# Narrower groups in a triangular inverse, and a router's norm computed inside the projection ahead of it

**Profile.** The page is one execution under the profiler, slowest core; times in us unless marked ns, Lnnn a source line. Parts: engine busy times, 40 slices in busy tenths (PEclk is TensorE's granted clock), DMA queues, the critical chain, the costliest instruction groups (busy, mean ns, idle before and its releaser), DMA issues. The chain is left out here.

```text
span 1701.1 us, 29858 instructions
## 1 busy us (share of the span) xinstructions
PE 1504.4 (88%) x12212; PEld 1250.1 (73%) x12212; DVE 997.1 (59%) x1515; ACT 673.6 (40%) x920; POOL 136.7 (8%) x249
## 2 busy tenths in 40 slices
PE   6978697999999989976447889999999999999996
PEld 6976385999999989846337767777777777777773
DVE  5645564576775468733654646666666665656653
ACT  4342333546443445401533324444444444444442
POOL 7000000001000001000100020000000010000000
PEclk9986699999999999969678889999999999999998
DMA  7422300445554746430232558888889889888880
GB/s 253 166 99 75 125 4 2 149 164 183 198 199 152 170 100 150 162 135 0 79 122 81 205 200 337 337 334 334 338 329 331 331 338 336 337 334 334 339 325 25
DMA packets 113224, 349.32 MB, mean 205 GB/s; under 512 B 9633, under 2 KB 33392, under 8 KB 96448
## 3 DMA queue, kind: packets, MB, share of 16 engines
q1 hardware_dynamic: 103184, 315.75, 51.8%
q0 software_dynamic: 8240, 27.40, 5.3%
q10 hardware_dynamic: 1664, 4.26, 0.7%
HBM read 345.15 MB, written 2.23 MB: 204 GB/s over the span
## 5 line engine op out<-in xcount | busy, mean ns | idle before, releaser
L2996 DVE TENSOR_TENSOR weights_lo<-raw_weights,weights_hi 128x2048 fp32r<-128x2048 f32 x99 | 223.8, 2288 | 82.5 <-ACT weights_hi L2900 82.5
L2900 ACT ACTIVATE weights_hi<-raw_weights 128x2048 fp32r<-128x2048 f32 x99 | 185.5, 1910 | 23.5 <-DMA raw_weights<-in_w_gate 19.8
L2702 PE MATMUL bank<-x_hi,weights_hi 128*128 128x256 f32 x544 | 154.8, 285 | 0.0
L2703 PE MATMUL bank<-x_lo,weights_hi 128*128 128x256 f32 x544 | 154.7, 284 | 0.0
L2704 PE MATMUL bank<-x_hi,weights_lo 128*128 128x256 f32 x544 | 154.7, 284 | 0.0
L411 PE MATMUL bank<-in_x_hi,in_w_hi 128*128 128x256 f32 (+2 forms) x456 | 133.3, 292 | 3.7 <-DVE in_w_lo L360 3.7
L411 PE MATMUL bank<-in_x_hi,in_w_lo 128*128 128x256 f32 (+2 forms) x456 | 131.7, 289 | 0.0
L411 PE MATMUL bank<-in_x_lo,in_w_hi 128*128 128x256 f32 (+2 forms) x456 | 131.4, 288 | 0.0
L2782 PE MATMUL bank<-raw_weights,gathered_pair 128*64 128x512 f32 x512 | 113.4, 595 | 0.0
L2702 PEld LDWEIGHTS bank<-x_hi,weights_hi 128*128 128x128 f32 x544 | 105.2, 193 | 2.3 <-issue 1.6
L1534 DVE TENSOR_TENSOR ffn_weights_lo<-weight_ring,ffn_weights_hi 128x2048 fp32r<-128x2048 f32 x33 | 75.6, 2292 | 53.4 <-ACT ffn_weights_hi L1529 53.4
(11 more groups left out here) (607 smaller groups left out, 3737.7 us busy)
## 6 DMA issues: line engine op xcount, KB each, us to landing
raw_weights<-in_w_gate SPq DMA_DIRECT2D x64, 1024.0 KB, 8.9
raw_weights<-in_w_up SPq DMA_DIRECT2D x64, 1024.0 KB, 9.0
raw_weights<-in_w_down SPq DMA_DIRECT2D x64, 1024.0 KB, 7.9
weight_ring<-in_w_in SPq DMA_DIRECT2D x17, 2048.0 KB, 9.2
mixer_memory<-in_w_ada SPq DMA_DIRECT2D x96, 256.0 KB, 3.9
weight_ring<-in_w_ffn_in SPq DMA_DIRECT2D x22, 1024.0 KB, 6.2
weight_ring<-in_w_ffn_out SPq DMA_DIRECT2D x5, 2048.0 KB, 7.7
weight_ring<-in_w_out SPq DMA_DIRECT2D x4, 2048.0 KB, 7.6
```

The lines of the kernel that those rows point to most:

```text
L2702: T.matmul(out_, hi[:, d, cut], x_hi[:, d, :], start=(d == 0), stop=False)
L2703: T.matmul(out_, hi[:, d, cut], x_lo[:, d, :], start=False, stop=False)
L2900: S.activation(w_hi[:, n % 4, :], raw_w[:, k % RAW, :], ACT.Copy).then_inc(s_hi.sem, 1)
L2996: V.tensor_tensor(w_lo[:, n % 4, :], raw_w[:, k % RAW, :], w_hi[:, n % 4, :].bitcast(F32), ALU.subtract).then_inc(s_lo.sem, 1)
```

**Timings so far.**

- median of 3 runs: 1706.25 us (1704.33 to 1706.89)
- profiled execution, its own time: 1702.79 us
- its span in the trace: 1701.1 us
- TensorE busy with matmuls: 1504.4 us, 88%
- VectorE busy: 997.1 us, 59%
- ScalarE busy: 673.6 us, 40%
- GpSimd busy: 136.7 us, 8%
- inverse of the delta rule: 746.8 to 798.5 us of the span
- last column block of the projection to the choice of experts: 917.1 to 940.0 us of the span

**Computes.**

```python
# the delta rule: a unit lower triangular system for each of 4 heads and 4 chunks of 64 tokens
L = jnp.where(strict, jnp.einsum('bhncd,bhnsd->bhncs', kb, kc) * decay, 0.0)
sol = lax.linalg.triangular_solve(L + jnp.eye(CHUNK, dtype=L.dtype), rhs,
                                  left_side=True, lower=True, unit_diagonal=True)
...
# the second block
x = x + g1[:, None] * token_mixer(h, ...)          # ends with the projection by w_out
h = rms_norm_2(x, norm2_w[l]) * (1.0 + sc2[:, None]) + sh2[:, None]
x = x + g2[:, None] * moe(h, ...)
...
# moe: the router
scores = jax.nn.sigmoid(xt @ w_router)             # 256 x 64
sel = scores + router_bias                         # then the 8 best experts of the 4 best groups
```

**Patch.** The inverse is called with four groups of two blocks in place of two groups of four, and its tiles are cut to the narrower width. The router's norm leaves its own stage: while the output projection runs, ScalarE squares each finished column block and GpSimd adds the squares up; TensorE sums the partitions in two matmuls behind the last block, and ScalarE's root and VectorE's reciprocal close that stage. Scaling and shifting move into the expert stage, block by block, and the logits' loop follows them with the column block outside and the token half inside, each half in a PSUM bank of its own. The loads of the router's weights and of the first expert pieces, and GpSimd's tables, move into the projection's stage. `place` is renamed `place_at` throughout (left out below).

```diff
-            shaped = lambda b: b[0:width, :].rearrange("p (a b) -> p a b", b=width)
+            shaped = lambda b: b[0:width, 0:per * width].rearrange("p (a b) -> p a b", b=width)
...
-                        s_lm.on(V.tensor_tensor(LM[0:width, i % 2], L[0:width, per * g:per * g + per, :],
+                        s_lm.on(V.tensor_tensor(LM[0:width, i % 2, 0:per], L[0:width, per * g:per * g + per, :],
...
-                        s_wc.on(S.activation(WW[0:width, i % 2], shaped(bank[i % 2]), ACT.Copy))
+                        s_wc.on(S.activation(WW[0:width, i % 2, 0:per], shaped(bank[i % 2]), ACT.Copy))
...
-        triangular_inverse(L2, X2, Tm2, LM2, WW2, P, 4, 2, range(1, 7))
+        triangular_inverse(L2, X2, Tm2, LM2, WW2, P, 2, 4, range(1, 7))
...
-        with nc.Block() as block:
-            @block.sync
-            def _(sp):
-                small_in.on(sp.dma_start(wr, a["w_router_2"][0].rearrange("(k p) e -> p k e", p=P)), 16)
-                for k in range(3):
-                    load_piece(sp, k)
...
-        rms_norm(xT, hB, lambda j: gain2[:, j:j + 1], lambda j: mod[:, 3 * KD + j:3 * KD + j + 1], T2, sq2, rs2)
+        def router_loads(sp):
+            done, by = slot_freed[W_OUT2 + 1]
+            sp.wait_ge(done.sem, by)
+            small_in.on(sp.dma_start(wr, a["w_router_2"][0].rearrange("(k p) e -> p k e", p=P)), 16)
+            for k in range(3):
+                load_piece(sp, k)
...
+        def router_tables(pool):
...
+            for j in range(1, KD - 1):
+                pool.wait_ge(s_sq3.sem, s_sq3.count(j + 1))
+                if j > 1:
+                    pool.wait_ge(s_acc3.sem, s_acc3.count(j - 1))
+                s_acc3.on(G.tensor_tensor(squares3[:, 0, :], squares3[:, 0, :], squares3[:, j, :], ALU.add))
+
+        def stream_squares(act, m):
+            if m == 0:
+                s_rs3.on(S.activation(rs3[:, 0:1], one_col, ACT.Sqrt))
+            act.wait_ge(dve_s.sem, mixed0 + m + 1)
+            s_sq3.on(S.activation(squares3[:, m, :], xT[:, m, :], ACT.Square))
+            if m == KD - 1:
+                act.wait_ge(s_sum3.sem, s_sum3.count(1))
+                act.wait_ge(s_rs3.sem, s_rs3.count(1))
+                s_rs3.on(S.activation(rs3, bank[0][:, 0:T2], ACT.Sqrt, bias=eps_rms, scale=1.0 / D))
+
+        def stream_sum(pe, m):
+            if m == KD - 1:
+                pe.wait_ge(s_acc3.sem, s_acc3.count(KD - 2))
+                T.matmul(bank[0][:, 0:T2], ones, squares3[:, 0, :], start=True, stop=False)
+                pe.wait_ge(s_sq3.sem, s_sq3.count(KD))
+                s_sum3.on(T.matmul(bank[0][:, 0:T2], ones, squares3[:, KD - 1, :], start=False, stop=True))
+
+        def stream_inverse(dve, m):
+            if m == KD - 1:
+                dve.wait_ge(s_rs3.sem, s_rs3.count(2))
+                s_rs3.on(V.reciprocal(rs3, rs3))
...
+                between={"sp": router_loads, "pool": router_tables, "pe": stream_sum, "act": stream_squares, "dve": stream_inverse})
...
-                for c in range(2):
-                    for k in range(KD):
-                        mm = T.matmul(bank[6][:, c * NE:c * NE + NE], hB[:, k, c * P:c * P + P], wr[:, k, :],
+                for k in range(KD):
+                    pe.wait_ge(s_hbs.sem, s_hbs.count(k + 1))
+                    for c in range(2):
+                        mm = T.matmul(bank[6 + c][:, 0:NE], hB[:, k, c * P:c * P + P], wr[:, k, :],
                                       start=(k == 0), stop=(k == KD - 1))
...
+                for j in range(KD):
+                    act.wait_ge(s_hb.sem, s_hb.count(j + 1))
+                    s_hbs.on(S.activation(hB[:, j, :], hB[:, j, :], ACT.Identity, bias=mod[:, 3 * KD + j:3 * KD + j + 1]))
                 split(0)
                 split(1)
                 act.wait_ge(s_logits.sem, 1)
-                S.activation(scores, bank[6][:, 0:2 * NE].rearrange("p (a b) -> p a b", b=NE), ACT.Sigmoid).then_inc(s_scores.sem, 1)
+                for c in range(2):
+                    S.activation(scores[:, c, :], bank[6 + c][:, 0:NE], ACT.Sigmoid).then_inc(s_scores.sem, 1)
...
+                for j in range(KD):
+                    s_hb.on(V.scalar_tensor_tensor(out=hB[:, j, :], in0=xT[:, j, :], scalar=gain2[:, j:j + 1], in1=rs3,
+                                                   op0=ALU.mult, op1=ALU.mult))
                 rest_of(0)
                 rest_of(1)
-                dve.wait_ge(s_scores.sem, 1)
+                dve.wait_ge(s_scores.sem, 2)
```

More of the change, by code:

```diff
@@ L124, in build, with place_at @@
         first_kept = arena.enter_context(nc.sbuf_tensor("mixer1_kept", [P, FIRST], F32))
-        def place(name, shape, at, dt=F32R):
+        def place_at(name, shape, at, dt=F32R):
             assert at % 8 == 0 and at + int(np.prod(shape[1:])) <= total
@@ L331, in _ @@
                     load_slots(sp, first_slot + n_slots + RING)
+                    if "sp" in between:
+                        between["sp"](sp)
                 @block.scalar
@@ L1479, in build @@
         arena.close()
-        f_hi = [place(f"ffn_weights_hi{i}", [P, PIECE], i * PIECE) for i in range(CUT)]
-        f_lo = [place(f"ffn_weights_lo{i}", [P, PIECE], (CUT + i) * PIECE) for i in range(CUT)]
+        f_hi = [place_at(f"ffn_weights_hi{i}", [P, PIECE], i * PIECE) for i in range(CUT)]
+        f_lo = [place_at(f"ffn_weights_lo{i}", [P, PIECE], (CUT + i) * PIECE) for i in range(CUT)]
         AT_X = -(-FIRST // 8) * 8
@@ L1484, in build @@
         AT_HID = AT_FMEM + 12 * T2
-        x_hi, x_lo = place("merge_x_hi", [P, 2 * KD, T2], AT_X), place("merge_x_lo", [P, 2 * KD, T2], AT_X + 2 * KD * T2)
-        fmem = place("ffn_memory", [P, 12, T2], AT_FMEM, F32)
+        x_hi, x_lo = place_at("merge_x_hi", [P, 2 * KD, T2], AT_X), place_at("merge_x_lo", [P, 2 * KD, T2], AT_X + 2 * KD * T2)
+        fmem = place_at("ffn_memory", [P, 12, T2], AT_FMEM, F32)
         merged = fmem[:, 0:KD, :]
-        parts = (x_hi, x_lo, [place(f"merge_w_hi{i}", [P, KD, P], AT_HID + i * D) for i in range(CUT)],
-                 [place(f"merge_w_lo{i}", [P, KD, P], AT_HID + (CUT + i) * D) for i in range(CUT)])
+        parts = (x_hi, x_lo, [place_at(f"merge_w_hi{i}", [P, KD, P], AT_HID + i * D) for i in range(CUT)],
+                 [place_at(f"merge_w_lo{i}", [P, KD, P], AT_HID + (CUT + i) * D) for i in range(CUT)])
         fx_hi, fx_lo = x_hi[:, KD:2 * KD, :], x_lo[:, KD:2 * KD, :]
@@ L1587, in build @@
                 between={"act": merge_act, "dve": merge_dve, "pool": add_squares}, late={3: s_mlo})
-        hid_hi = place("ffn_hidden_hi", [P, FT - KD, T2], AT_HID)
-        hid_lo = place("ffn_hidden_lo", [P, FT - KD, T2], AT_HID + (FT - KD) * T2)
+        hid_hi = place_at("ffn_hidden_hi", [P, FT - KD, T2], AT_HID)
+        hid_lo = place_at("ffn_hidden_lo", [P, FT - KD, T2], AT_HID + (FT - KD) * T2)
         ffn_hi = [x_hi[:, k, :] if k < KD else hid_hi[:, k - KD, :] for k in range(FT)]
@@ L1598, in build @@
         SECOND = LOW + KD * T2
-        second_kept = place("mixer2_kept", [P, SECOND], 0, F32)
+        second_kept = place_at("mixer2_kept", [P, SECOND], 0, F32)
         view = Memory(second_kept, 0, SECOND).view
@@ L1610, in build @@
         assert AT_PARTS2 >= 2 * CUT * PIECE
[L1611 to L1615, removed]
+        w2_hi = [place_at(f"in2_w_hi{i}", [P, KD, P], AT_PARTS2 + i * D) for i in range(CUT)]
+        w2_lo = [place_at(f"in2_w_lo{i}", [P, KD, P], AT_PARTS2 + (CUT + i) * D) for i in range(CUT)]
+        x2_hi = place_at("in2_x_hi", [P, KD, T2], AT_PARTS2 + 2 * CUT * D)
+        x2_lo = place_at("in2_x_lo", [P, KD, T2], AT_PARTS2 + 2 * CUT * D + KD * T2)
+        squares2 = place_at("second_squares", [P, KD, T2], AT_HID, F32)
         ba = small[:, 0:64].rearrange("p (k c) -> p k c", c=8)
@@ L1806, in build @@
         MIX2 = (total - AT_MIX2) // 8 * 8
-        m2 = Memory(place("mixer2_memory", [P, MIX2], AT_MIX2, F32), 0, MIX2)
+        m2 = Memory(place_at("mixer2_memory", [P, MIX2], AT_MIX2, F32), 0, MIX2)
         qkv = m2.take(12, T2)
@@ L1987, in build @@
         MIX2B = AT_MIX2 - AT_PARTS2
-        m2b = Memory(place("mixer2_late", [P, MIX2B], AT_PARTS2, F32), 0, MIX2B)
+        m2b = Memory(place_at("mixer2_late", [P, MIX2B], AT_PARTS2, F32), 0, MIX2B)
         Dm = m2b.take(2 * GH, P)
@@ L2462, in mixer_out @@
                                           op0=ALU.mult, op1=ALU.add)
[L2463 to L2467, removed]
         arena.close()
@@ L2567, in load_piece @@
             sp.dma_start(piece_view(raw_w[:, k % RAW, :], t), rows).then_inc(raw_ready[k % RAW].sem, 16)
-        with nc.Block() as block:
-            @block.sync
-            def _(sp):
-                small_in.on(sp.dma_start(wr, a["w_router_2"][0].rearrange("(k p) e -> p k e", p=P)), 16)
-                for k in range(3):
-                    load_piece(sp, k)
[L2576 to L2583, removed]
-                pool.wait_ge(pool_s.sem, pool_s.value)
-                pool_s.on(G.memset(gb, 1.0))
```

(28 more changed lines are left out.)

**After the run.** Faster: a run takes 1.5% less time than it did.

The changed kernel takes 1682.62 us (median of 4 runs, 1676.29 to 1683.15) against 1706.57 us before: ratio 0.9853, 95% interval 0.9827 to 0.9878, so 24 us less where 22 were forecast. The profiled execution is the fastest of the four, 1676.29 us, with a span of 1674.6 us.

A forecast was written before the change was run, and what follows sets the result against it. It took two stretches to hold the whole core up, the inverse (TensorE waiting for updates) and the router's norm. Gains of 13.5 and 8.5 us, 22 us, took 1706.25 to 1684 us, between 1679 and 1691.

The forecast's parts named there:

- A group's next product needs the update of its last correction, and the other group is not far enough ahead.: Inverse, two groups: TensorE waits 1.42 us of each 4.34 us step for VectorE's update; with four groups it is three steps old.
- 24 steps of 1.46 us, some 38 us in all; 13.5 us gained.: Inverse with four groups: 35 us of steps, minus 2, plus about 5, some 38 us in place of 51.7.
- The 5 us for filling the pipe and the cold engine: Inverse: filling the pipe while the engine is still cold adds about 5 us to the 24 steps.
- VectorE's three operations take a little over 1.1 us a step, so TensorE sets the pace.: Inverse: VectorE's three half-wide operations take a little over 1.1 us a step, under TensorE's 1.46 us.
- About 8.5 us from the norm.: Router's norm: 7.6 us from last gated column block to reciprocal, little more than 0.99 us behind it; together about 8.5 us.
- a boundary: Router's norm: first item in the old 9.1 us from last column block to reciprocal, before squares, sum and root; no size given.
- the 0.99 that VectorE waited for the scores: Behind the reciprocal: little more than VectorE's 0.99 us wait is won, as shifts, weight splits and remainders still precede the choice.
- The expert stage only moves forward.: Expert stage behind the router: it only moves forward; no gain of its own in the 22 us sum.
- The way to slower: Inverse: narrow steps run product, copy, correction, update serially, near 2.9 us each, 24 of them 70 us; kernel 1716 us; slower 0.02.

**Why the prediction was right.**

**The cause.** The kernel is 24 us faster, 1682.6 in place of 1706.6, because TensorE no longer waits inside the delta rule's inverse (51.7 to 36.3 us of the profile) and because the norm's squares and sum, the loads and GpSimd's tables are done while the output projection still works (22.4 to 13.9 us from its last column block to the choice of experts). Alone, the inverse's part took the kernel to 1688.8 us and the norm's part to 1698.1, against 1706.9.

**"A group's next product needs the update of its last correction, and the other group is not far enough ahead."** This was the main step and it held. With four groups TensorE is busy 35.1 of 36.3 us, where it had been busy 36.0 of 51.7: its work didn't change, its waiting went. That the distance is needed, and that narrower operations alone don't do it, was shown by making each product wait for the update of two steps ago at the same width: a step went from 1.39 to 2.47 us, the stretch to 57.4 us, and the kernel to 1706.2.

**"24 steps of 1.46 us, some 38 us in all; 13.5 us gained."** Right in kind, 1.9 us too small. A step took 1.39 us. The 1.46 was half of the old step less its one long wait, 4.34 less 1.42, and this still held the end of the step's last products. In the kernel before:

```profile
761.00 1.06 PE L1234 MATMUL bank<-mixer_late 128*128 128x128 f32 x8
761.89 1.06 PE L1238 MATMUL bank<-mixer_late 128*128 128x128 f32 x8
```

The eight matmuls of a line are followed by the next eight 0.89 us after their start (761.00 to 761.89), but by the profile, which models the ends of matmuls, they end after 1.06. With nothing ready to follow, the step counted the last 0.17 us in full; in the changed kernel the next step's matmuls start before this end (at 758.66 us, where the ones ahead end at 758.82). The forecast's term for the step was too large by this, 24 times 0.07 or 1.7 us, nearly all of the miss. The 5 us for filling the pipe and the cold engine were right: 36.3 less the 24 steps (33.4), plus the 1.8 that the last level saves without its second correction, leaves 4.7. The granted clock was 0.58 of the upper level over the first 8 us of the stretch, close to the lower of its two levels, 1.2 of 2.4 GHz, and 1.00 behind.

**"VectorE's three operations take a little over 1.1 us a step, so TensorE sets the pace."** It held. From the first update's start to the end of the mask they took 1.09 us (one begins 0.34 and 0.33 us behind the other, and the last runs 0.42), and VectorE waited some 0.3 us in each step.

**"About 8.5 us from the norm."** Measured 8.53, though in somewhat other parts. The reciprocal starts 1.75 us behind the last column block in place of 9.10: 7.35 us (7.6 forecast, with 1.5 in place of the 1.75). The old 9.10 us began with what the forecast called a boundary, a small stage of its own in which SyncE issued the loads and GpSimd wrote its tables. VectorE stood still through it:

```profile
920.20 1.43 DVE L245 TENSOR_TENSOR raw_weights<-kept 128x256 f32<-128x256 f32 x4 [2.67 <-PEq L2569]
```

So some 2.65 of the 7.35 us come from drawing that stage into the projection, and the other 4.7 from the norm's squares and sum; no run separates the two. The squares that moved into the projection don't hold it up: its last column blocks follow each other by 2.9 us before and after. The stage boundary that now follows the reciprocal costs 0.29. Behind it 1.47 us are won, where the forecast had only the 0.99 that VectorE waited for the scores: the first split also follows the shifts without a boundary, 3.72 us behind the first scaling in place of 4.10. Both rest on the scores being ready in time; with the logits started behind all shifts VectorE waited 1.29 us for them again.

**The bank for each half's logits** has no time of its own in these traces. It comes with the loop's order, in which the sums of both token halves are open at once. The Trainium skill's page "PSUM — Partial Sum Buffer", section "The four PSUM rules", says that two sums open at once in one bank, on the same partitions, can't both begin with the flag that clears the bank's marks of what has been written: the second would clear the first one's, whose next product would then overwrite and not add; no run here put both halves in one bank under the new order.

**"The expert stage only moves forward."** It held: from the choice to the first expert product took 14.55 us before and 14.53 after. With the norm's part alone the stage behind took 746.9 us against 746.6 before. Over all six profiles this length lies between 743.1 and 746.9 us. The three with both parts have the shorter ones, 743.1 to 744.3, and the three with one part or none 746.1 to 746.9; with one profile each it isn't shown whether that is chance.

**The way to slower,** every narrow step run one operation after another, didn't come about: copy, updates and mask all fit beside the products. How near it lay is shown by the run whose products waited for the update of two steps ago: that one wait made a step 2.47 us, where this way had forecast 2.9, and the inverse 57.4 us, longer than with two groups; the kernel took 1706.2 us, as before the change.

**What to carry to other kernels.**

When two groups take turns on an engine and it still waits, look at which step made the value that the next product needs: with one step between them, an update behind a long correction is exposed; with three it is hidden, at the same number of products. Here the narrower groups paid because the other engines' operations, 1.09 us of VectorE in a step of 1.39, still fitted under the products. A norm ahead of a serial stretch can be gathered block by block in the stage that makes its input, so that only the last block's square, the sum and the root remain; what then ends the wait (here the weights' split on VectorE) sets how much more an earlier score is worth.

**What the runs showed of the hardware.**

GpSimd's addition of squares, 128x256 in float32, took 1.46 to 1.47 us beside VectorE's subtraction of two SBUF operands, and 0.74 us alone. The changed kernel's timeline, one addition of each kind and the subtraction:

```profile
894.32 1.47 POOL L2591 TENSOR_TENSOR third_squares<-third_squares 128x256 f32<-128x256 f32 x1 [1.41 <-ACT third_squares L2597]
896.71 0.74 POOL L2591 TENSOR_TENSOR third_squares<-third_squares 128x256 f32<-128x256 f32 x1 [0.91 <-ACT third_squares L2597]
```

```profile
893.97 1.23 DVE L362 TENSOR_TENSOR out_w_lo<-weight_ring,out_w_hi 128x1024 fp32r<-128x1024 f32 x1 [0.67 <-ACT out_w_hi L343]
```

The slow addition ends 0.59 us behind the subtraction's end (895.20 to 895.79), and so do the three others of its kind, while the subtraction takes 1.23 us as it did before. The Trainium skill's page "SBUF — State Buffer", section "SBUF: two separate sides", says that a GpSimd operation that reads SBUF and a VectorE operation with two SBUF inputs take turns on one pair of ports and that the later one is held up for the whole instruction. The trace agrees that the later one, GpSimd here, is held up; that it ended 0.59 us behind the subtraction, and not its 0.74, leaves 0.15 us that wasn't. Here it cost nothing, since the additions had 2.9 us a block.

A table load for the root stood beside the sum before and now stands in the projection, at 1.28 us either way. The Trainium skill's page "ScalarE: Activation LUTs", section "What ACT_TABLE_LOAD costs", gives 1283 ns and 1380 ns more for a drain. The traces agree with the first; the second doesn't show: the load for the scores ran from 913.20 to 914.48 us, 0.03 behind the split that ended at 913.17, and the sigmoid started at 914.49.
